# Expert results scattered as 32 rows of 4 KB, and a reordered routing stage, in a decoder layer with 32 experts

**Trace summary.** The page is one execution under the profiler, slowest core; times in us unless marked ns, Lnnn a source line. Parts: engine busy times, 40 slices in busy tenths (PEclk is TensorE's granted clock), DMA queues, the critical chain, the costliest instruction groups (busy, mean ns, idle before and its releaser), DMA issues.

```text
span 1586.2 us, 32649 instructions
## 1 busy us (share of the span) xinstructions
PE 1409.1 (89%) x12980; PEld 704.1 (44%) x12980; DVE 429.6 (27%) x1004; ACT 205.8 (13%) x504; POOL 334.1 (21%) x329
## 2 busy tenths in 40 slices
PE   7999998897878999988899988899988989989881
PEld 5778776684442434323344333334333334333330
DVE  2212444434464212212032122121221212211125
ACT  0103000233000111101111011111111101111010
POOL 5322200001132222211122211213112212122012
PEclk9999896558876999999999999999999999999995
DMA  9264002204034899999999999999999999999953
GB/s 303 58 121 78 27 27 90 80 1 171 19 133 172 322 407 405 402 406 410 410 386 408 402 408 411 409 401 356 405 411 407 404 412 398 411 405 406 416 211 113
DMA packets 109733, 460.89 MB, mean 291 GB/s; under 512 B 34226, under 2 KB 51902, under 8 KB 60416
## 3 DMA queue, kind: packets, MB, share of 16 engines
q1 hardware_dynamic: 82320, 425.44, 66.8%
q0 software_dynamic: 26672, 31.20, 8.6%
q10 hardware_dynamic: 592, 2.13, 0.3%
HBM read 442.21 MB, written 22.37 MB: 293 GB/s over the span
## 4 chain that ended last, share of the span: by engine, by line
PE 33%; DMA 22%; DVE 6%; SPq 6%; issue 2%; ACT 0%; DVEq 0%; POOLq 0%
DMA ring<-in_w_moe_dram 21%; PE PS L1337 17%; PE PS L1359 13%; SPq L474 3%; DVE mix L1877 2%; SPq L504 1%; PE PS L1350 1%; DVE qmT L1882 1%; DVE qmT L1884 1%; PE PS L1329 1%; DVE qmT L1881 1%; DVE qmT L1878 1%; PE PS L1319 1%; SPq L478 1%; SPq L508 0%
## 5 line engine op out<-in xcount | busy, mean ns | idle before, releaser
L1337 PE MATMUL PS<-ring,mix 128*32 128x512 f32 x5376 | 609.5, 600 | 63.4 <-DMA ring<-in_w_moe_dram 52.5
L1337 PEld LDWEIGHTS PS<-ring,mix 128*32 128x32 f32 x5376 | 164.2, 110 | 468.2 <-issue 337.8
L755 POOL DMA_INDIRECT expert_rows<-mix,smalls x84 | 133.6, 1591 | 785.3 <-issue 539.2
L1877 DVE TENSOR_TENSOR mix<-PS,kn 128x512 f32<-128x512 f32 x84 | 58.1, 691 | 598.0 <-PE PS L1337 592.8
L1359 PE MATMUL PS<-ring,mix 128*32 128x256 f32 x3328 | 187.0, 380 | 0.0
L1359 PEld LDWEIGHTS PS<-ring,mix 128*32 128x32 f32 x3328 | 104.7, 110 | 69.5 <-issue 0.5
L746 POOL DMA_INDIRECT mix<-x_rows,smalls x84 | 88.1, 1049 | 64.6 <-issue 32.9
L1022 PE MATMUL PS<-xT,ring 128*128 128x280 f32 x384 | 93.3, 404 | 0.0
L1010 PE MATMUL PS<-ring,xT 128*128 128x256 f32 (+1 forms) x400 | 92.9, 394 | 0.2 <-ACT kmT L826 0.2
L925 ACT COPY mix<-PS 128x512 f32<-128x512 f32 (+1 forms) x48 | 24.1, 535 | 527.3 <-PE PS L1329 527.3
L1022 PEld LDWEIGHTS PS<-xT,ring 128*128 128x128 f32 x384 | 73.6, 193 | 20.2 <-DVE mix L1471 1.5
(11 more groups left out here) (370 smaller groups left out, 1060.2 us busy)
## 6 DMA issues: line engine op xcount, KB each, us to landing
ring<-in_w_moe_dram SPq DMA_DIRECT2D x320, 1024.0 KB, 23.9
xT<-in_w_moe_dram SPq DMA_DIRECT2D x32, 1024.0 KB, 25.7
X<-in_w_moe_dram SPq DMA_DIRECT2D x32, 1024.0 KB, 27.9
ring<-in_w_in_dram SPq DMA_DIRECT2D x9, 1024.0 KB, 17.6
ring<-in_w_out_dram SPq DMA_DIRECT2D x4, 1024.0 KB, 8.9
X<-in_x_prompt_dram SPq DMA_DIRECT2D x4, 512.0 KB, 5.8
ring<-in_state_mlstm_C_dram POOLq DMA_DIRECT2D x1, 2048.0 KB, 16.3
ring<-in_w_in_dram SPq DMA_DIRECT2D x8, 256.0 KB, 6.8
```

Of the source, the lines that this page charges most:

```text
L755: nc.gpsimd.indirect_dma_start(out=y_blocks, out_offset=bass.IndirectOffsetOnAxis(ap=lists[a][:, g, 1:2].bitcast(U32), axis=0), in_=ysb[g] ...
L1337: ins = mm(bank(BANK0[a] + g)[32 * t:32 * t + 32, :], xgT[XBUF[a][g]][:, P * (k % 2) + 32 * (k // 2):P * (k % 2) + 32 * (k // 2) + 32], sl ...
L1877: link(V.tensor_tensor(ht, bank(BANK0[a] + g), b1b, ALU.add))
```

**Old kernel.**

| what | value |
|---|---|
| time, median of 3 runs | 1589.08 us (1583.16 to 1590.9) |
| the profiled execution: its own time, its span | 1588.0 us, 1586.2 us |
| mean granted TensorE clock | 0.922 |
| busy: PE, DVE, ACT, POOL | 1409.1, 429.6, 205.8, 334.1 us |
| DMA moved | 460.89 MB, mean 291 GB/s |
| scatter instructions on POOL (L755) | 84, mean 1591 ns |
| gather instructions on POOL (L746) | 84, mean 1049 ns |
| weighting on ACT (L940, 128x256) | 84, mean 474 ns |
| chain that ended last, largest lines | weight transfers 21%, PE L1337 17%, PE L1359 13%, list issues (L504) 1% |

**Task.**

```python
logits = (xf @ w_router + b_router)
top_v, top_i = lax.top_k(logits, TOP_K)          # 4 of 32
gates = jax.nn.softmax(top_v, axis=-1)
...
h = xb @ w1[e] + b1[e]                           # 1024 -> 2048
x_glu = jnp.minimum(h[:, 0::2], SWIGLU_LIMIT)
x_lin = jnp.clip(h[:, 1::2], -SWIGLU_LIMIT, SWIGLU_LIMIT)
a = x_glu * jax.nn.sigmoid(SWIGLU_ALPHA * x_glu) * (x_lin + 1.0)
y = a @ w2[e] + b2[e]                            # 1024 -> 1024
out[token] += y * gate[token, e]                 # segment_sum in the reference
x = layer_norm(DN_ALPHA * x + out)
```

**Patch.** Results of a group are put side by side: ScalarE writes the four column quarters, which lie in four blocks of 32 partitions of PSUM, into one block of 32 partitions, 1024 columns wide, and the scatter adds 32 rows of 4 KB. Each expert's list comes in by one transfer with a broadcast source instead of four. In the routing stage, ranking and places of an earlier tile move between the halves of the projection, the last tile's transposes go to other PSUM banks, the gate transposes go ahead of the order's products, and the bias additions of two tiles go ahead of the first list read.

```diff
-        ysb = [mf[:, 3584 + 256 * i:3840 + 256 * i] for i in range(4)]
+        ysb = [mf[32 * i:32 * i + 32, 3584:4608] for i in range(4)]
...
             def load_list(e, a, m, first=None):
-                for c in range(4):
-                    src = table[bass.ds(e, 1), :, 0:n, :] if first is None else ...
-                    sp.dma_start(raw[a][32 * c:32 * c + 32].rearrange("p g w -> p (g w)"),
-                                 src.rearrange("e i g w -> (e i) (g w)")).then_inc(list_in[m % 2], 16)
+                src = table[bass.ds(e, 1), :, 0:n, :] if first is None else ...
+                sp.dma_start(raw[a].rearrange("p g w -> p (g w)"),
+                             src.rearrange("e i g w -> e i (g w)").to_broadcast([4, 32, 4 * n])).then_inc(list_in[m % 2], 16)
...
-                nc.gpsimd.indirect_dma_start(out=y_blocks, out_offset=bass.IndirectOffsetOnAxis(
-                    ap=lists[a][:, g, 1:2].bitcast(U32), axis=0), in_=ysb[g], in_offset=None,
-                    compute_op=ALU.add, bounds_check=4 * NTOK - 1, oob_is_err=False).then_inc(y_out[g], 16)
+                nc.gpsimd.indirect_dma_start(out=y_dram, out_offset=bass.IndirectOffsetOnAxis(
+                    ap=lists[a][0:32, g, 1:2].bitcast(U32), axis=0), in_=ysb[g], in_offset=None,
+                    compute_op=ALU.add, bounds_check=NTOK - 1, oob_is_err=False).then_inc(y_out[g], 16)
...
             def weighted(group, a, g, free):
-                nc.scalar.mul(ysb[g], bank(BANK0[a] + g)[:, 0:256], raw[a][:, g, 2:3]).then_inc(y_done, 1)
+                for t in range(4):
+                    ins = nc.scalar.mul(ysb[g][:, 256 * t:256 * t + 256], bank(BANK0[a] + g)[32 * t:32 * t + 32, 0:256],
+                                        raw[a][32 * t:32 * t + 32, g, 2:3])
+                ins.then_inc(y_done, 1)
...
 TensorE, turn_x1(i)
-                if i:
+                if 0 < i < NT:
                     pe.wait_ge(lg_done, i)
-                if i >= 2:
-                    pe.wait_ge(place_ready, i - 1)
+                    pe.wait_ge(place_ready, i)
                 for k in range(KT):
-                    ins = tr(bank(6 + k // 4)...
+                    ins = tr(bank((6 if i < NT else 0) + k // 4)...
...
 TensorE, loop over tiles
                 project(i, 0)
+                if i >= 2:
+                    rank_tokens(i - 2)
                 project(i, 1)
                 if i < NT:
                     turn_rows(i + 1)
                 turn_x1(i - 1)
-                if i >= 2:
-                    rank_tokens(i - 2)
                 logits(i - 1)
...
 VectorE, loop over tiles
                 residual_half(i, 0)
+                if i >= 2:
+                    give_places(i - 2)
+                    gates_by_expert(i - 2)
                 residual_half(i, 1)
                 centre(i)
                 if i < NT:
                     turned_rows(i + 1)
                 turned_x1(i - 1)
-                if i >= 2:
-                    give_places(i - 2)
-                    gates_by_expert(i - 2)
                 normalise(i)
...
             give_places(NT)
+            gates_by_expert(NT, gt_ready)
...
-            gates_by_expert(NT, gt_ready)
...
-            read_list(0, 0, 64, [16 * PRIME] * 4)
             dve.wait_ge(x1_out, 16 * (NT + 1))
             for tt in range(NT + 1):
+                if tt == 2:
+                    read_list(0, 0, 16, [16 * PRIME] * 4)
```

More of the change, by code:

```diff
@@ L224, in decoder_layer @@
     x1_blocks = x1_dram.rearrange("t (c n) -> (t c) n", c=4)
-    y_blocks = y_dram.rearrange("t (c n) -> (t c) n", c=4)
     table_rows = table.rearrange("e i g w -> (e i g) w")
@@ L501, in load_list @@
                 n = GROUPS[a]
-                for c in range(4):
-                    src = table[bass.ds(e, 1), :, 0:n, :] if first is None else table[bass.ds(e, 1), :, bass.ds(first, n), :]
-                    sp.dma_start(raw[a][32 * c:32 * c + 32].rearrange("p g w -> p (g w)"),
-                                 src.rearrange("e i g w -> (e i) (g w)")).then_inc(list_in[m % 2], 16)
+                src = table[bass.ds(e, 1), :, 0:n, :] if first is None else table[bass.ds(e, 1), :, bass.ds(first, n), :]
+                sp.dma_start(raw[a].rearrange("p g w -> p (g w)"),
+                             src.rearrange("e i g w -> e i (g w)").to_broadcast([4, 32, 4 * n])).then_inc(list_in[m % 2], 16)
             def expert_at(count):
@@ L1259, in turn_x1 @@
                 pe.wait_ge(x1_done, i + 1)
-                if i:
+                if 0 < i < NT:
                     pe.wait_ge(lg_done, i)
-                if i >= 2:
-                    pe.wait_ge(place_ready, i - 1)
+                    pe.wait_ge(place_ready, i)
                 for k in range(KT):
-                    ins = tr(bank(6 + k // 4)[:, P * (k % 4):P * (k % 4) + r], X[0:r, tt, P * k:P * k + P], ident[0:r, 0:r])
+                    ins = tr(bank((6 if i < NT else 0) + k // 4)[:, P * (k % 4):P * (k % 4) + r], X[0:r, tt, P * k:P * k + P], ident[0:r, 0:r])
                 ins.then_inc(x1_mm, 1)
@@ L1272, in logits @@
                     pe.wait_ge(router_in, 32)
+                if i == NT:
+                    pe.wait_ge(lg_done, NT)
                 for k in range(KT):
@@ L1279, in rank_tokens @@
                 pe.wait_ge(sel_ready, i + 1)
-                pe.wait_ge(x1_cp, min(i + 2, NT + 1))
+                pe.wait_ge(x1_cp, i + 1)
                 if i:
@@ L1303, in _ @@
             mm(bank(2)[0:E, E:E + 1], SUM[:, NT, :], ones[:, 0:1], start=True, stop=True).then_inc(count_mm, 1)
-            pe.wait_ge(order_hot, 1)
-            mm(bank(3)[0:1, 0:E], tokid[0:E, 0:1], hot, start=True, stop=True).then_inc(order_mm, 1)
-            mm(bank(3)[0:1, E:2 * E], rankc, ident[0:E, 0:E], start=True, stop=True).then_inc(order_mm, 1)
             pe.wait_ge(gt_ready, 1)
@@ L1311, in _ @@
             ins.then_inc(gt_mm, 1)
+            pe.wait_ge(order_hot, 1)
+            mm(bank(3)[0:1, 0:E], tokid[0:E, 0:1], hot, start=True, stop=True).then_inc(order_mm, 1)
+            mm(bank(3)[0:1, E:2 * E], rankc, ident[0:E, 0:E], start=True, stop=True).then_inc(order_mm, 1)
             pe.wait_ge(gt_cp, 1)
@@ L1429, in _ @@
             for c in range(4):
-                V.memset(cadd[32 * c:32 * c + 32, :], float(c))
+                V.memset(cadd[32 * c:32 * c + 32, 0:1], float(c))
+            V.memset(cadd[:, 1:2], 0.0)
             V.memset(wgp, 0.0)
@@ L1700, in _ @@
             link(V.tensor_scalar(vals[:, :, :, 0], tokid.unsqueeze(2).to_broadcast([P, NT + 1, TOPK]), 4.0, None, ALU.mult))
-            link(V.tensor_copy(vals[:, :, :, 1], vals[:, :, :, 0]))
+            link(V.tensor_copy(vals[:, :, :, 1], tokid.unsqueeze(2).to_broadcast([P, NT + 1, TOPK])))
             link(V.tensor_scalar(keyr0, iota[0:E, :], -1.0, None, ALU.mult))
@@ L1737, in turned_x1 @@
                 r = NS if small(TILES[i]) else P
+                b0 = 6 if i < NT else 0
                 dve.wait_ge(x1_mm, i + 1)
-                link(V.tensor_copy(x1T[:, :, 0:r], PS[:, 6:8, :].rearrange("p b (k n) -> p (b k) n", n=P)[:, :, 0:r]), x1_cp)
+                link(V.tensor_copy(x1T[:, :, 0:r], PS[:, b0:b0 + 2, :].rearrange("p b (k n) -> p (b k) n", n=P)[:, :, 0:r]), x1_cp)
             def choose(i):
@@ L1838, in _ @@
                                             ALU.mult, ALU.add), y_ready)
-            read_list(1, 1, 64, [16 * PRIME] * 4)
+            read_list(1, 1, 16, [16 * PRIME] * 4)
             link(V.tensor_scalar(times128, iota[0:1, 0:4], float(P), None, ALU.mult))
@@ L1888, in expert @@
                 if not (isinstance(n, int) and n + 2 >= E):
-                    read_list(ahead, a, j * 32 * ROUND + 64 * (1 + (a + 2) // 2),
+                    read_list(ahead, a, j * 8 * ROUND + 16 * (1 + (a + 2) // 2),
                               [scattered_before(j, a - 1, g) for g in range(GROUPS[ahead])])
@@ L1909, in _ @@
                     link.start_round(q)
-                    read_list(0, 0, q * 64 + 64 * (AHEAD // 2 + 1),
+                    read_list(0, 0, q * 16 + 16 * (AHEAD // 2 + 1),
                               [q * 16 + 16 * (ROUNDS * YUSE[g] + PRIME) for g in range(4)])
```

**Forecast.** The prediction took DMA transfers to bound the expert stage, closely followed by TensorE. From 1589 us it took 11 for the scatter and 5 for routing and added 2.5 at the end: 1575.5 us, range 1557 to 1589.

**Effect.** The kernel now needs 1.0% less time.

The changed kernel takes 1573.58 us (median; 1566.16 to 1575.37), the kernel before in the same comparison 1589.99 us. The ratio is 0.9897, with a 95% interval of 0.9853 to 0.994. The profiled execution took 1574.63 us, its span is 1572.7 us.

The account below looks back on a forecast made before the run.

Parts of the forecast that it names:

- the pricing of the scatter and of what is lost of it: Expert stream: scatter, about half its queue, at the weights' cost per byte frees 17 us, of which 11 us were taken.
- The expert stage is bound by the DMA engines: From 560 to 1540 us: DMA engines full, TensorE closely following at 93% busy; only shortening a byte's way through DMA counts.
- The scatter gives 11 us: Expert stream: same bytes in a quarter of the rows bring the scatter nearer the weights' 0.27% per MB, saving 11 us.
- Of the 17 us only 11 come through: Expert stream: 1.8% of 980 us cut to 11 us, for 4 KB rows falling short and four-group experts awaiting TensorE.
- The routing stage gives 5 us: Ahead of the stream: moved places and gates give 3.1 us, adding first and one list issue about 2 us.
- An earlier start moves the whole stream: Start of the expert stream: the ring is already full there, so the 5 us gained before it count whole.
- ScalarE's four weightings hide, except at the end: Expert stream: four products, perhaps 1.9 us, hide behind a second product's 3.6 us; after the last group they cost 1.5 us.
- The tail costs 2.5 us: Kernel end: 1.5 us for ScalarE's products after the last group, 1 us for the longer-rowed last scatter landing later.
- The way to the other side: Expert stream: adding 4 KB rows, 10% dearer, holds up weights; with ScalarE's delay about 1595 us; slower by over 0.5%: 0.10.

**Why the prediction came out right, and which step of it failed.**

The change made the kernel 1.03% faster, 1573.58 against 1589.99 us; the prediction was 1575.5 us within 1557 to 1589. The main cause is that the results are added to memory in 32 rows of 4 KB instead of 128 of 1 KB: done alone this took the kernel from 1585.9 to 1575.45 us and the stream of experts, from the first product with expert weights to the last weighting, from 1047.2 to 1035.4 us. The DMA engines bound that stream, and adding 4 KB in one packet took 331 ns of an engine's time where adding it in four packets of 1 KB took 410. The rest came from the reordered routing stage, which became 5.8 us shorter when done alone. The step that failed is the pricing of the scatter and of what is lost of it; two errors there nearly cancelled, so that part of the number is luck.

- **The expert stage is bound by the DMA engines.** Right. Where the queue of gather and scatter gave up 1.1% of their time, the stream lost 1.1% (11.8 us), and where it gave up 4.0%, by a scatter of a quarter of the result, 3.8% (40.3 us). ScalarE's own time did not show there: between 1100 and 1400 us it was busy for 70.9 us instead of 36.4 with the longer rows, and the stream was shorter all the same.
- **The scatter gives 11 us.** Right in size: 11.8 us alone, 10.1 us in the stream of the full change. The reasoning behind it failed. It took gather and scatter for equal halves of a queue at 78 ns per packet of about 1 KB, made dear by short rows; at the weights' cost per byte the scatter's half would free 17 us. The 78 ns is the mean of three kinds of packet: 102 ns for an added row of 1 KB, 160 ns for four gathered rows, and about 10 ns for the many that hold only a few bytes. The runs showed that the scatter held 5.3 of the queue's 7.5%, that the gather with its 1 KB rows was already near the weights' cost (0.30% against 0.27% per MB), and that adding to memory is the dear part: overwriting the same 1 KB rows instead took 25.8 us off the stream. Longer rows reach 0.56% per MB from 0.71%, far from 0.27%. Of the 250 ns by which 4 KB added as short rows cost more than 4 KB gathered, longer rows remove 79, and 171 stay with the adding.
- **Of the 17 us only 11 come through, since 4 KB rows do not quite reach the weights' cost and experts of four groups wait for TensorE.** The first reason was right and much too weak, as just told. The second was wrong: the engine time that was freed, 1.1% of 1047 us or 11.5 us, came through in full. That the 11 us came out is luck: the half that was priced was too small a part of the queue, and a saving in it that was too large a part of its price was then cut by a round figure.
- **The routing stage gives 5 us.** Nearly right: 6.0 us in the full change. Counted from the first RMS power, the normalisation behind the moved places and gates ended 2.3 us earlier, where 3.1 were forecast; the bias products began 4.5 us earlier, as the gate transposes no longer stood behind the order of the experts, which the prediction did not count; the last bias addition ended 6.0 us earlier, as the products ran in 17.5 us instead of 19.0 once their stop of 1.1 us was gone. The one-transfer list read made the stage 0.3 us shorter when tried alone, and the order of the additions makes it needless there: with the reordering alone the products ran unbroken beside eight list issues.
- **An earlier start moves the whole stream.** Right: with the reordering alone the stream stayed at 1047.7 us against 1047.2, and the stage before it was 5.8 us shorter.
- **ScalarE's four weightings hide, except at the end.** Right for the time. They are not wholly hidden: in the first four-group expert VectorE waited 2.47 us for the sigmoid, against 0.91 before. TensorE's waits for VectorE's products in the stream grew from 16.0 to 18.6 us while its waits for weights fell from 50.5 to 41.1 us; but they were 18.1 us too with ScalarE's work as before and the 1 KB rows overwritten, so the growth is not shown to be ScalarE's. After the last group the four cost 1.4 us (1.90 against 0.47 us).
- **The tail costs 2.5 us.** Mis-sized: it grew by 0.5 us. ScalarE's 1.4 us and the last scatter's 0.3 us (3.13 against 2.87 us to land) were there, but from the landing of that scatter to the end it took 29.3 us instead of 30.5: the read-back of the rows took 3.24 us instead of 5.55, and about half of that was lost again, since the statistics of the first tile now stood behind it. That read varies, and no cause in the change is shown for it: it took 3.2 us with the list reads or the routing order changed alone, and 4.66 us with the scatter changed alone, whose tail was 1.3 us longer than before.
- **The way to the other side**, that adding 4 KB rows is slower per byte and holds up weights, did not happen: the scatter's engine time per MB fell by a fifth. Its figure of about 1595 us does not follow from its terms either: 10% of half the queue's 7.5% is 3.7 us of 980, which with 5 us off for routing and 2.5 us for the tail gives 1590 us, and the delay on ScalarE that would have to be the other 5 us was given no size.

Adding itself is separated from row length: with 4 KB rows and nearly as many packets, overwriting instead of adding took the stream from 1035.4 to 1018.1 us. What stays open is the smaller part, the 79 ns by which four added rows of 1 KB cost more than one of 4 KB: no run separates a cost of each packet from a cost of each row's read and write in memory. The whole-kernel gain of a single run also carries a stretch that wanders: the code before the first RMS power, the same in all kernels, ended between 352.1 and 364.6 us in the traces, so small effects were read from the stages.

**What to carry to other kernels.**

Where a stage is bound by DMA engines, price each queue by its share of engine time per MB, and split a queue by what its transfers do before blaming row length: here a gather with the same 1 KB rows was cheap and an adding scatter cost more than twice as much. A scatter that adds is worth laying out in longer rows, here 4 KB for 1 KB, even if another engine with slack must work four times as long for it; a plain one gained little from it, and not having to add at all would be worth more than either. Work ahead of a stream whose buffers are already full was worth its whole length here.

**What the runs showed of the hardware.**

- Rows of 1 KB that an indirect transfer adds to memory cost 5.3% of 16 engines over 900 us for about 7.5 MB, overwritten ones about 2.2%. The Trainium skill, "DMA: Bandwidth & Descriptors", section "SDMA does more than copy", says that the DMA engines add in a compute unit in line with the data; the trace shows that this way is not free here: a packet of 4 KB took 331 ns when it was added, and 163 ns in the mean when it overwrote or was gathered.
- Added rows of 1 KB went one to a packet of 102 ns, plain ones four to a packet of about 160 ns (7468 packets of 512 B to 2 KB against 76).
- GpSimd's issue of an indirect scatter took 1591 ns for 128 added rows, 1340 for 32 of 4 KB and 1339 for 32 of 1 KB, so it went by rows and not by bytes, and 1001 (128 rows) and 880 ns (32 rows) when they only overwrite:

```profile
L755 POOL DMA_INDIRECT expert_rows<-mix,smalls x84: 982/1001/1028, 540.9 to 1524.4; - x84
```

That row is of the overwriting kernel with 1 KB rows (shortest, median and longest in ns, first and last start).
